# A decoder layer's inputs laid out transposed in memory, norm weights applied in SBUF, first products chunk by chunk

## The diff under test

The host lays out x and mem a second time with channels on the partitions (x_t, mem_t), the parameters as 98 columns, and B and C with states on the partitions. hT and memT are loaded straight from memory, and VectorE and ScalarE multiply them by the norm's weights in SBUF, a chunk at a time. TensorE's transposes of x, mem, the parameters and C are gone, and 8 transposes instead of 16 precede the first product. The blocks u, q0, q1 and kv are computed chunk by chunk for both tiles, their weights loaded in four parts; x itself is loaded after q0's weights. qm comes ahead of mk and mv. The diff, cut to its core:

```diff
-    ["gparam"] + [f"xT{t}{h}" for t in range(TT) for h in range(2)]
-    + ["param", "u0", "u1", "q00", "q01", "cparam", "q10", "q11"]
-    + ["kv0"]
-    + [f"memT{t}{h}" for t in range(TT) for h in range(2)]
-    + ["kv1"]
-    + [f"mk{t}" for t in range(TT)] + [f"mv{t}" for t in range(TT)] + [f"qm{t}" for t in range(TT)]
+    [f"{name}{t}" for name in ("u", "q0", "q1", "kv", "qm", "mk", "mv") for t in range(TT)]
...
-BLOCKS = (["u", "q0", "q1", "kv", "mk", "mv", "qm"] + [f"gate{n}" for n in (2, 3, 0, 1, 4, 5)]
+BLOCKS = (["u", "q0", "q1", "kv", "qm", "mk", "mv"] + [f"gate{n}" for n in (2, 3, 0, 1, 4, 5)]
...
+XT_PARTS = (0, 2, 4, KD)
+PARTS = {"u": (0, 1, 2, 4), "q0": (0, 2, 4, 6), "q1": (0, 2, 4, 6), "kv": (0, 2, 4, 6)}
...
-                if name == "u":
-                    for i, ks in enumerate((slice(0, 1), slice(1, 2), slice(2, 4))):
-                        sp.dma_start(slot8[:, ks, :], src[:, ks, :]).then_inc(u_part_in[i], 16)
-                    slot8, src = slot8[:, 4:8, :], src[:, 4:8, :]
+                if name in PARTS:
+                    lo = PARTS[name]
+                    for i in range(3):
+                        if name == "u" and i < 3:
+                            ks = slice(XT_PARTS[i], XT_PARTS[i + 1])
+                            sp.dma_start(hT[:, ks, :], x_t[:, ks, :]).then_inc(xT_in[i], 16)
+                        sp.dma_start(slot8[:, lo[i]:lo[i + 1], :], src[:, lo[i]:lo[i + 1], :])\
+                            .then_inc(part_in[name][i], 16)
+                    slot8, src = slot8[:, lo[3]:KD, :], src[:, lo[3]:KD, :]
                 sp.dma_start(slot8, src).then_inc(loaded[n % RING], 16)
 
-            for t in range(TT):
-                for h in range(2):
-                    sp.dma_start(xres[:, t, 512 * h:512 * h + 512],
-                                 x[P * t:P * t + P, 512 * h:512 * h + 512]).then_inc(x_in[t][h], 16)
             load_block(0)
             load_block(1)
             for t in range(TT):
+                sp.dma_start(xres[:, t, :], x[P * t:P * t + P, :]).then_inc(x_in[t], 16)
+            for t in range(TT):
                 sp.dma_start(posi[:, t:t + 1], positions[P * t:P * t + P].unsqueeze(1)).then_inc(posi_in, 16)
-            for v, dst in ((ssm_b_re, b_re), (ssm_b_im, b_im)):
-                for h in range(2):
-                    sp.dma_start(dst[STATE * h:STATE * h + STATE, :, :],
-                                 v.rearrange("(q h) s c -> h s q c", h=2)[h]).then_inc(bc_in, 16)
             load_block(2)
+            sp.dma_start(at(74, 2, 256), b_c[:, 0:2, :]).then_inc(bc_in, 16)
+            sp.dma_start(at(78, 2, 256), b_c[:, 2:4, :]).then_inc(cr_in, 16)
+            load_block(3)
+            load_block(4)
+            sp.dma_start(memT, mem_t).then_inc(memT_in, 16)
             sp.dma_start(mem_tm, mem.rearrange("(t p) n -> p t n", p=P)).then_inc(mem_in, 16)
-            for i, v in enumerate((ssm_c_re, ssm_c_im)):
-                for r in range(2):
-                    src = v.rearrange("(r q h) c s -> r h q c s", r=2, h=2)[r]
-                    for h in range(2):
-                        sp.dma_start(c_raw[:, i, r, STATE * h:STATE * h + STATE], src[h]).then_inc(cr_in, 16)
-            load_block(3)
+            load_block(5)
             for v, dst in ((swa_q_gain, gain_q), (swa_k_gain, gain_k), (swa_sinks, sink)):
...
-            for n in range(4, 10):
+            for n in range(6, 10):
...
-            def row(v):
-                return v.unsqueeze(0)
-
-            act.dma_start(gprm[:, :], attn_norm_g.rearrange("(k p) -> k p", p=P)).then_inc(gprm_in, 16)
-            act.dma_start(ldt_raw[32:48, :], ssm_log_dt.rearrange("(q h) -> q h", h=2)).then_inc(ldt_in, 16)
-            for i, v in enumerate((ssm_a_re, ssm_a_im)):
-                act.dma_start(prm[16 * i:16 * i + 16, :], v.rearrange("(q h) s -> q (h s)", h=2)).then_inc(prm_in, 16)
+            act.dma_start(gT_all[:, :], columns[:, 0:24]).then_inc(gains_in, 16)
+            act.dma_start(prmT[:, :], columns[:, 24:98]).then_inc(prm_in, 16)
...
-            def empty_gained(name, dst, g):
-
-                wait_full(act, name)
-                for i in range(4):
-                    ins = nc.scalar.mul(dst[:, i, :], bank(name)[:, P * i:P * i + P], g[:, i:i + 1])
-                ins.then_inc(bank_free[BANK[name]], 1)
...
-            act.dma_start(prm[48:72, :], b_gate.rearrange("(c p) -> c p", p=P)).then_inc(prm_in, 16)
-            act.dma_start(prm[72:73, :], row(mem_q_gain)).then_inc(prm_in, 16)
-            act.dma_start(prm[73:74, :], row(mem_k_gain)).then_inc(prm_in, 16)
-            act.dma_start(prm[74:82, :], mem_norm_g.rearrange("(k p) -> k p", p=P)).then_inc(prm_in, 16)
-            act.dma_start(prm[82:90, :], ffn_norm_g.rearrange("(k p) -> k p", p=P)).then_inc(prm_in, 16)
             act.wait_ge(pool_step, 1)
-            nc.scalar.copy(gT_all[:, 8:24], half[:, :])
-            wait_emptied(act, "gparam")
-            for t in range(TT):
-                empty_gained(f"xT{t}1", hT[:, 4:8, P * t:P * t + P], gT_all[:, 4:8])
-            for t in range(TT):
-                for h in range(2):
-                    act.wait_ge(x_in[t][h], 16)
+            nc.scalar.copy(at(90, 16), half[:, :])
+            act.wait_ge(gains_in, 16)
+            act.wait_ge(xT_in[2], 16)
+            for k in range(4, KD):
+                nc.scalar.mul(hT[:, k, :], hT[:, k, :], gT_all[:, k:k + 1]).then_inc(hT_high, 1)
+            act.wait_ge(prm_in, 16)
+
+            act.wait_ge(angle_ready, 1)
+            nc.scalar.activation(tb[:, 10:12, :], tb[:, 8:10, :], ACT.Sin).then_inc(sin_done, 1)
+
+            act.wait_ge(angle_ready, 2)
+            nc.scalar.activation(rope[:, 2:4, :, :], rope[:, 0:2, :, :], ACT.Sin).then_inc(sin_done, 1)
+            for t in range(TT):
+                act.wait_ge(x_in[t], 16)
                 if t:
                     act.wait_ge(sq_done, t)
                 square(xres[:, t, :], t)
-            wait_full(act, "param")
-            nc.scalar.copy(gT_all[:, 8:24], bank("param")[:, 74:90])
-            nc.scalar.copy(prmT[:, :], bank("param")[:, 0:74]).then_inc(bank_free[BANK["param"]], 1)
-
-            act.wait_ge(angle_ready, 1)
-            nc.scalar.activation(tb[:, 10:12, :], tb[:, 8:10, :], ACT.Sin).then_inc(sin_done, 1)
-
-            act.wait_ge(angle_ready, 2)
-            nc.scalar.activation(rope[:, 2:4, :, :], rope[:, 0:2, :, :], ACT.Sin).then_inc(sin_done, 1)
...
-            wait_full(act, "cparam")
-            cp = bank("cparam").rearrange("p (i r n) -> p i (r n)", i=2, r=2)
-            nc.scalar.copy(at(78, 2, 256), cp).then_inc(bank_free[BANK["cparam"]], 1)
             for t in range(TT):
                 empty_scaled(f"q1{t}", q_tm[:, t, 512:1024], 1, t)
+            for t in range(TT):
+                empty_scaled(f"kv{t}", kv_tm[:, t, :], 1, t)
+            act.wait_ge(memT_in, 16)
+            for k in range(KD):
+                nc.scalar.mul(memT[:, k, :], memT[:, k, :], gT_all[:, 8 + k:9 + k]).then_inc(memT_ready, 1)
             act.wait_ge(mem_in, 16)
             for t in range(TT):
                 act.wait_ge(sq_done, 2 + t)
                 square(mem_tm[:, t, :], 2 + t)
-            empty_scaled("kv0", kv_tm[:, 0, :], 1, 0)
-            for t in range(TT):
-                for h in range(2):
-                    empty_gained(f"memT{t}{h}", memT[:, 4 * h:4 * h + 4, P * t:P * t + P],
-                                 gT_all[:, 8 + 4 * h:12 + 4 * h])
-            empty_scaled("kv1", kv_tm[:, 1, :], 1, 1)
+            for t in range(TT):
+                empty_scaled(f"qm{t}", qm_tm[:, t, :], 1, t)
...
-            keep_clock(bank("xT00"), 16)
-            for t in range(TT):
-                for h in range(2):
-                    pe.wait_ge(x_in[t][h], 16)
-                    transposes(f"xT{t}{h}", [xres[:, t, P * k:P * k + P] for k in range(4 * h, 4 * h + 4)])
-                if t == 0:
-                    pe.wait_ge(gprm_in, 16)
-                    transposes("gparam", [gprm[:, :]])
-
-            def first_products():
-
-                w = ring[:, SLOT_OF["u"], :].rearrange("p (k n) -> p k n", k=KD)
-                o = [begin(f"u{t}") for t in range(TT)]
+            keep_clock(bank("u0"), 8)
+
+            def both_tiles(blk):
+
+                w = ring[:, SLOT_OF[blk], :].rearrange("p (k n) -> p k n", k=KD)
+                o = [begin(f"{blk}{t}") for t in range(TT)]
                 for k in range(KD):
-                    if k == 4:
-                        wait_block("u")
-                    elif k < 3:
-                        pe.wait_ge(u_part_in[k], 16)
+                    if k == PARTS[blk][3]:
+                        wait_block(blk)
+                    elif k in PARTS[blk]:
+                        pe.wait_ge(part_in[blk][PARTS[blk].index(k)], 16)
+                    if blk == "u" and k < 4:
+                        pe.wait_ge(hT_low, k + 1)
+                    elif blk == "u":
```

(142 more changed lines are left out.)

## The program it belongs to

```python
def rmsnorm(x, g, eps):
    xf = x.astype(jnp.float32)
    y = xf * lax.rsqrt(jnp.mean(xf * xf, axis=-1, keepdims=True) + eps)
    return (y * g.astype(jnp.float32)).astype(x.dtype)
...
    # x and mem: 256 x 1024 f32; w_in: 1024 x 5632; 32 experts, 4 of them per token
    h = rmsnorm(x, attn_norm_g[l], NORM_EPS)
    proj = h @ w_in[l]
    u, q_swa, k_swa, v_swa, q_mem, gate_logits = jnp.split(proj, offs, axis=-1)
    y_ssm = s5_branch(u, ssm_log_dt[l], ssm_a_re[l], ...)
    y_swa = swa_branch(q_swa, k_swa, v_swa, positions, ...)
    mem_h = rmsnorm(mem, mem_norm_g[l], NORM_EPS)
    mk, mv = jnp.split(mem_h @ w_mem_kv[l], 2, axis=-1)
    y_mem = mem_branch(q_mem, mk, mv, mem_q_gain[l], mem_k_gain[l])
    gates = jax.nn.sigmoid((gate_logits + b_gate[l]).astype(jnp.float32))
    merged = gates[0] * (y_ssm @ w_br_ssm) + gates[1] * (y_swa @ w_br_swa) + gates[2] * (y_mem @ w_br_mem)
    x = x + merged @ w_out[l]
    x = x + moe_ffn(rmsnorm(x, ffn_norm_g[l], NORM_EPS), w_router[l], ..., w_mlp1[l], w_mlp2[l])
```

## Where the time went without the edit

| | us |
|---|---|
| median of 3 runs | 1254.95 |
| lowest, highest | 1254.42, 1255.10 |
| the profiled execution, its own time | 1254.55 |
| its span in the profile | 1252.8 |
| TensorE busy | 1234.5 (99%) |
| VectorE, ScalarE, GpSimd busy | 293.4, 226.7, 92.8 |
| DMA, mean over the span | 361 GB/s |

### Profiler output for the unedited kernel

How to read it: one execution, slowest core, us unless ns; L and a number is a source line. 1 busy time by engine, 2 the same in 40 slices (tenths; PEclk the granted TensorE clock), 3 DMA queues, 4 the chain that set the end, 5 groups by cost and what they waited for, 6 DMA issues and landing times.

```text
span 1252.8 us, 17212 instructions
## 1 busy us (share of the span) xinstructions
PE 1234.5 (99%) x7095; PEld 582.3 (46%) x7095; DVE 293.4 (23%) x692; ACT 226.7 (18%) x429; POOL 92.8 (7%) x190
## 2 busy tenths in 40 slices
PE   9999999999999999999999999999999999999987
PEld 5447887888534333343433334343433334343423
DVE  5976126404221011110101021010101111010101
ACT  3315447600211111010101111010111101010101
POOL 1294800000200000000000000000000000000000
PEclk9999999999999999999999999999999999999999
DMA  8832418266899999999999999999999999999996
GB/s 288 287 134 84 157 32 313 85 269 222 352 411 420 430 426 429 429 429 428 427 429 428 429 428 427 428 428 429 428 428 427 429 429 428 428 428 429 429 427 258
DMA packets 63999, 452.63 MB, mean 361 GB/s; under 512 B 15430, under 2 KB 17560, under 8 KB 38872
## 3 DMA queue, kind: packets, MB, share of 16 engines
q1 hardware_dynamic: 63488, 451.52, 87.7%
q10 hardware_dynamic: 472, 0.57, 0.1%
HBM read 448.79 MB, written 1.05 MB: 359 GB/s over the span
## 4 chain that ended last, share of the span: by engine, by line
PE 85%; DMA 8%; SPq 3%; ACT 1%; DVE 1%; POOL 1%; issue 1%; another core or an unknown queue 0%; ACTq 0%; DVEq 0%; POOLq 0%
PE ps L1485 32%; PE ps L1530 15%; PE ps L1235 10%; DMA arena<-in_w_mlp 8%; PE ps L1075 7%; PE ps L1546 4%; PE ps L1449 4%; PE ps L1511 2%; PE ps L1318 2%; PE ps L1499 2%; SPq L445 2%; SPq L535 1%; PE ps L1100 1%; PE ps L1060 1%; PE ps L1578 1%
## 5 line engine op out<-in xcount | busy, mean ns | idle before, releaser
L1485 PE MATMUL ps<-arena 128*64 128x512 f32 x2048 | 466.5, 597 | 6.6 <-DMA arena<-in_w_mlp 6.5
L1485 PEld LDWEIGHTS ps<-arena 128*64 128x64 f32 x2048 | 138.4, 136 | 275.9 <-issue 264.5
L1530 PE MATMUL ps<-arena 128*64 128x512 f32 x1024 | 230.7, 597 | 0.8 <-DMA arena<-in_w_mlp 0.8
L2080 DVE TENSOR_SCALAR arena<-ps 128x512 f32<-128x512 f32 x32 | 22.1, 691 | 737.5 <-PE ps L1499 737.5
L1235 PE MATMUL ps<-arena 128*128 128x256 f32 x704 | 155.4, 380 | 0.6 <-ACT arena L823 0.5
L1235 PEld LDWEIGHTS ps<-arena 128*128 128x128 f32 x704 | 132.6, 190 | 21.2 <-issue 3.7
L1530 PEld LDWEIGHTS ps<-arena 128*64 128x64 f32 x1024 | 69.5, 136 | 147.6 <-issue 143.6
L1075 PE MATMUL ps<-arena 128*128 128x512 f32 x192 | 82.9, 592 | 0.0
L1449 PEld LDWEIGHTS ps<-arena 128*128 128x128 f32 x480 | 55.8, 191 | 24.3 <-issue 24.3
L950 ACT ACTIVATE arena<-arena 128x512 f32<-128x512 f32 x32 | 37.5, 1172 | 150.0 <-DVE arena L2080 150.0
L946 ACT COPY arena<-ps 128x512 f32<-128x512 f32 x32 | 18.8, 587 | 244.2 <-PE ps L1511 244.2
(11 more groups left out here) (210 smaller groups left out, 715.7 us busy)
## 6 DMA issues: line engine op xcount, KB each, us to landing
arena<-in_w_mlp SPq DMA_DIRECT2D x188, 2048.0 KB, 32.1
arena<-in_w_in SPq DMA_DIRECT2D x10, 2048.0 KB, 8.6
arena<-in_w_mlp SPq DMA_DIRECT2D x8, 1024.0 KB, 9.4
arena<-in_w_mem_kv SPq DMA_DIRECT2D x2, 2048.0 KB, 12.4
arena<-in_w_br_swa SPq DMA_DIRECT2D x2, 2048.0 KB, 11.8
arena<-in_w_out SPq DMA_DIRECT2D x2, 2048.0 KB, 7.7
arena<-in_w_br_ssm SPq DMA_DIRECT2D x1, 2048.0 KB, 7.6
arena<-in_w_br_mem SPq DMA_DIRECT2D x1, 2048.0 KB, 7.5
```

The costliest lines, as they stand in the source:

```text
L1485: ins = mm(ps[SLOTS * h:SLOTS * h + SLOTS, H0 + n, :], hgT[:, k, SLOTS * par:SLOTS * par + SLOTS], w[:, 512 * q:512 * q + 512], start=(k = ...
L1530: ins = mm(ps[SLOTS * o:SLOTS * o + SLOTS, b, :], src[:, r, :], w[:, 512 * o:512 * o + 512], start=(r == 0), stop=(r == KD - 1), skip_grou ...
```

## Measured

Run time went up by 0.99%.

The changed kernel took 1266.97 us (median of 4 runs, 1266.10 to 1268.44) against 1254.98 us for the kernel before: a ratio of 1.0099, 95% interval 1.0087 to 1.0110. It is 12.0 us slower. The profiled execution spans 1264.6 us, against 1252.8 us.

What follows compares the result with a forecast made beforehand. TensorE, busy all of the first 100 us, was taken to bound the kernel where the change acts. Gains of 2.2 + 0.44 + 1.75 = 4.4 us and some 0.4 us more gave 1250.1 us, range 1248.0 to 1252.6 us.

Steps and rivals of the forecast that it cites:

- Whatever leaves TensorE's queue moves everything behind it forward: In TensorE's first 100 us, always busy: removing transposes of x, parameters, C and mem brings all later work forward.
- The products start at 5.6 us, u ends near 20.1 us, 2.2 us gained: First block u: products start near 5.6 us, not 8.17; u ends near 20.1 us against 22.29, gaining 2.2 us.
- 0.44 us and 1.75 us go between the blocks: Between TensorE's projection blocks: pieces of 0.44 us and 1.75 us disappear with the transposes.
- Some 0.4 us more as the memory queries are evacuated earlier: At the scaling of hT: it no longer waits for the memory queries' evacuation, some 0.4 us more gained.
- x, mem and the small parameters have slack: Loads of x, mem and small parameters: they arrive in larger pieces and have slack; no time given.
- Later loads are released by TensorE, so the expert stream shifts by as much: Expert stream, at 427 to 430 GB/s until the end: starts and ends earlier by as much as TensorE gains.
- The strongest way to a longer time was the clock falling during u: Block u: TensorE starves chunk by chunk, clock halves for half a block, 6.9 us more, near 1257 us; slower 0.04.

## Looking back

### Why the prediction was wrong

The prediction was 1250.1 us, 4.8 us faster. The kernel became 12.0 us slower. The main cause of that is an order on ScalarE and GpSimd, a term that the prediction put at nothing without a word: ScalarE's squares of mem went behind both kv evacuations and the scaling of memT, from 51 us to 66 us. GpSimd waits for them and takes its work in order, so the six table products behind that wait began at 69.7 us instead of 55.3 us, the head norms on VectorE followed, and the scaling of hT ended at 122.6 us instead of 110.1 us. TensorE, whose transposes wanted the PSUM bank that this scaling reads, stood idle for 14.5 us and then ran at the 1.2 GHz level until about 126 us. The kernel before, with its squares of mem moved behind the kv evacuations and nothing else, took 1267.33 us (ratio 1.0097, 1.0080 to 1.0114); the changed kernel with the squares back ahead of the kv evacuations took 1255.57 us (ratio 1.0004, 0.9995 to 1.0014). GpSimd's own part is shown too: with the tables put ahead of the wait for the squares, and the squares left late, the kernel took 1257.79 us (ratio 1.0017, 1.0007 to 1.0027). The Trainium skill, "TensorE: Matmul & The Clock Gate", in the section "Architectural detail: the array is 16× 32×32, not 1× 128×128", calls the queues of ScalarE and VectorE strict FIFO, and that of GpSimd so for each of its cores. The trace agrees: GpSimd idled 41.87 us ahead of the mem factors, until 68.74 us, although the tables, put first, could start at 38.0 us.

*Whatever leaves TensorE's queue moves everything behind it forward.* This is the step that failed: it holds only while the other engines' work arrives in time, and that work moved back by 12.5 us. Even with the squares put back it failed for the gain. TensorE was 99% busy, but VectorE's chain met it with about 1.2 us to spare: the scaling of hT ended at 110.1 us where TensorE would have wanted its bank near 111.3 us (40 transposes from 108.96 us in 4.58 us, the bank wanted after 20). A lead at TensorE beyond that is spent waiting unless the chain moves as well. With the squares put back TensorE came 3.8 us early, waited 2.8 us there, ran the next 20 transposes in 4.07 us, and the time was that of the kernel before.

*The products start at 5.6 us, u ends near 20.1 us, 2.2 us gained.* They started at 4.92 us. But u ended near 21.3 us (the four blocks u, q0, q1 and kv end at 62.53 us, less 96 records at 0.429 us), a gain of 1.0 us. The first six or so records came 0.855 us apart instead of 0.43 us until 10.0 us, with 8 transposes and a gap of 1.2 us ahead of them; the granted clock reads 1.00 there, though the pace is that of half the clock. With the squares put back, this slow pace cost no time that can be seen: with 16 transposes instead of 8 the pace was full, TensorE waited 1.6 us for weights until 10.25 us, and the ratio was the same 1.0004 (0.9994 to 1.0013). The limit was then the arrival of the data, as the prediction had it, but at the third chunk of channels instead of the fifth.

*0.44 us and 1.75 us go between the blocks.* Right: the last block ended 3.15 us early, close to 1.0 + 0.44 + 1.75.

*Some 0.4 us more as the memory queries are evacuated earlier.* It never came. In the kernel before the scaling of hT did wait 0.47 us for that evacuation, and with the squares put back this wait was gone; but VectorE's norms of mk, ahead of the scaling, came 0.65 us later, and it ended at 110.3 us instead of 110.1 us.

*x, mem and the small parameters have slack.* Right of the arrival of mem, for which no engine shows a wait in the trace; but what reads mem had moved in ScalarE's program, and there was no slack in that.

*Later loads are released by TensorE, so the expert stream shifts by as much.* Right for the delay: the long run of branch products began at 254.18 us before and at 266.58 us in the changed kernel, 12.4 us later, for a time 12.0 us longer. For a lead it is not shown in one execution: with the squares put back and the scaling of hT moved, those products began 1.05 us earlier and the median was 1.6 us shorter, but the profiled execution itself spans 1253.1 us against 1252.8 us.

*The strongest way to a longer time was the clock falling during u.* The granted clock reads 1.00 there, and the slow first records are all that was seen of it there. The clock fell to 0.50 between 111 and 113 us, in the long wait, and cost about 1.5 us of the 12.

What of the lead can be had: with the squares put back and the scaling of hT moved into a gap of VectorE, between the sums and the norms of mk, the kernel took 1253.42 us (ratio 0.9987, 0.9978 to 0.9996). The same move on the kernel before gave 1.0001 (0.9992 to 1.0010). Of the 3.1 us with which the gates' products began, 1.35 us were left 26 us later, where ScalarE waits for the Toeplitz transfers. That this wait, and not another beside it, takes the rest is read from the trace; no run moved these transfers.

### What to carry to other kernels

When a change reorders the work of several engines, follow each moved instruction to what waits for it, through the engines that are mostly idle too: GpSimd was busy 7% of the span and still passed on a delay of 14.4 us, of which 12.5 us reached TensorE's bank. Before work is taken off a saturated engine, look up at its next few meeting points how early the other side arrives; here 1.2 us of slack bounded a gain of 3 us. A norm factor that nobody needs yet can hold up, in an in-order queue, work whose inputs are ready; but see also what that work will run beside. With the tables put first they started 17 us earlier than before the change, and the kernel still took 1257.79 us, as they then ran beside VectorE's large products.

### What the runs showed of the hardware

GpSimd and VectorE slow each other when VectorE takes a product of two SBUF operands beside a GpSimd product. VectorE's timeline with the squares put back, while GpSimd runs its tables:

```profile
60.18 4.16 DVE L1625 TENSOR_TENSOR sq<-arena 128x512 f32<-128x512 f32 x1
64.38 0.69 DVE L1771 TENSOR_REDUCE arena<-sq 128x8 f32<-128x512 f32 x1
```

and of the changed kernel, with GpSimd idle:

```profile
57.94 0.69 DVE L1625 TENSOR_TENSOR sq<-arena 128x512 f32<-128x512 f32 x1
58.67 0.69 DVE L1771 TENSOR_REDUCE arena<-sq 128x8 f32<-128x512 f32 x1
```

The same product of two SBUF operands takes 4.2 us or 0.69 us; the reduction of one operand 0.69 us in both. With the tables put first, even a copy of 16 columns took 3.7 us, near the 3.9 us of one GpSimd product, and the six large products of VectorE grew from 15.5 to 26.8 us, while GpSimd's grew from 3.9 to 6.2 us. The Trainium skill, "SBUF — State Buffer", section "Who interferes with whom", says that a VectorE instruction with two SBUF inputs contends with a GpSimd instruction that reads SBUF, that a copy can too if it enters a two-port mode, that then whoever issues first keeps the shared ports for its whole instruction, and that reductions on trn2 never contend. These rows agree, as far as lengths can tell. The late tables of the changed kernel thus ran beside an idle VectorE (31.4 us of idle time ahead of the head norms), and VectorE's sums, done by 65 us instead of 78 us, earned nothing by it.
